# First expert's rows by 256-column products, and layer 0's mixer gate moved into its weights

### Which function is being tuned?

```python
def modulate(x, g, shift, scale):
    return rmsnorm(x, g) * (1 + scale) + shift

def ec_moe(h, w_router, w_gate, w_up, w_down):
    b, n, d = h.shape
    cap = EC_CAPACITY * n // N_EXPERTS                       # 64 rows per expert
    logits = jnp.einsum('bnd,de->ben', h, w_router, preferred_element_type=jnp.float32)
    aff = jax.nn.softmax(logits, axis=1)
    g, idx = lax.top_k(aff, cap)
    xs = jax.vmap(lambda hb, ib: hb[ib])(h, idx)
    a = jnp.einsum('becd,edf->becf', xs, w_gate)
    u = jnp.einsum('becd,edf->becf', xs, w_up)
    y = jnp.einsum('becf,efd->becd', jax.nn.silu(a) * u, w_down) * g[..., None].astype(h.dtype)
    return jax.vmap(lambda yb, ib: jnp.zeros((n, d), yb.dtype).at[ib.reshape(-1)].add(yb.reshape(-1, d)))(y, idx)

# layer 0:  x = x + g_m * (ox @ mla_w_out[m])          (latent attention, 8 heads)
# layer 1:  x = x + g_m * short_conv_mixer(hx, ...)
# both:     x = x + g_f * ec_moe(modulate(x, norm_ffn[i], sh_f, sc_f), router_w[i], ...)
```

### What was edited?

In both layers the rows of expert 0 are computed with the one-hot matrix as the stationary operand and the token rows as the moving one, 256 columns at a time (16 products for 64 before); ScalarE copies the two results to the tile `xs`, and four transposes turn them. Two products of 512 columns whose result nobody reads stand ahead. The products that find the row numbers of expert 0 (`first_slots`) move from the middle of its gate products to a place ahead of them. The chunk that lies aside is now number 3 (up, second half) and no longer number 4 (down, first half); its last 256 KB go to `xs`, and are loaded after the transposes. In layer 0 GpSimd multiplies the mixer's gate into the output weights, in sixteen operations on 128x512, and each step of the first tile's product waits for its own; VectorE's multiplication is gone.

```diff
...
@@ -186,7 +186,7 @@
         CONV_SLOT = {(1, 0): 6, (2, 0): 7, (0, 0): 8, (1, 1): 0, (2, 1): 1, (0, 1): 2}
         OUT_SLOT, HT1_SLOT, SUMS_SLOT = (6, 5), 3, 4
         CHUNKS = 6 * E
-        ASIDE = 4
+        ASIDE = 3
         RING = [n for n in range(CHUNKS) if n != ASIDE]
         PIECES = {RING[SLOTS]: 4, RING[SLOTS + 1]: 2, RING[SLOTS + 3]: 2}
         SPLIT = sorted(PIECES)
@@ -281,7 +281,7 @@
         xs, xsT, pick, tok_ids, y_s, hid = (view(small, n * BANK, BANK) for n in range(6))
         hidT = hid
-        aside = [(gate_mix[:, 0:BANK], gate_mix[:, BANK:D]), ada_part, (pick, tok_ids), (y_s, aff_room)]
+        aside = [(gate_mix[:, 0:BANK], gate_mix[:, BANK:D]), ada_part, (pick, tok_ids), (y_s, xs)]
         cond_in, vec_in, misc_in = sem("cond_in"), sem("vec_in"), sem("misc_in")
@@ -323,7 +323,7 @@
             "part_ok", "lg_done", "lg_neg", "lg_exp", "lg_aff", "affT_ps"))
         xn_st0, xn_st1 = layer_sems("xn_st0_", "xn_st1_")
         cst_ps, cst_ok, slots_f, slots_T, slots_ready = (sem(n) for n in ("cst_ps", "cst_ok", "slots_f", "slots_T", "slots_ready"))
-        count_in = sem("count_in")
+        count_in, xs_first = sem("count_in"), sem("xs_first")
         aside_in, tok_ok, pick_ok, silu_ok = sem("aside_in"), sem("tok_ok"), sem("pick_ok"), sem("silu_ok")
         (used, half_used, xs_in0, xs_in1, xs_T, xs_mod, hid_ok, hid_T, hidT_ok,
          y_ok, spread, added) = layer_sems(
@@ -540,10 +540,6 @@
                 sp.dma_start((gate_mix, ada_both, small[:, 2 * BANK:4 * BANK])[m], aside_rows(L)[:, m, :]).then_inc(aside_in, 16)
-            def load_aside_half(L):
-
-                sp.dma_start(aff_room, aside_rows(L)[:, 3, BANK:FF]).then_inc(aside_in, 16)
-
             def load_aside_rest(L):
                 sp.wait_ge(xn_st0[L], 16 * XT // 2)
...
@@ -1019,21 +1013,20 @@
             def mixer_out(L):
                 if L == 0:
-                    pe.wait_ge(mixw_in[0], 16)
                     pe.wait_ge(unit_added, UNITS)
                     pe.wait_ge(oT_ready, HEADS)
                 else:
-                    pe.wait_ge(w_scaled, 2 * KC)
+                    pe.wait_ge(w_scaled, 4 * KC)
                     pe.wait_ge(z_ready, KC - 1)
                 def product(t, h, ks):
                     if ks[0] == 0:
                         if t >= 2 and h == 0:
                             pe.wait_ge(sq, XT * L + t - 1)
-                        if L == 0 and t == 0 and h == 1:
-                            pe.wait_ge(out_half_in, 16)
                         if L == 1 and t == 2 and h == 0:
                             pe.wait_ge(z_ready, KC)
                     for k in ks:
+                        if L == 0 and t == 0:
+                            pe.wait_ge(w_scaled, h * KC + k + 1)
                         last = mm(PS[:, 2 * (t % 2) + h, :], mixT[L][:, k, t * P:(t + 1) * P], w_out[L][h][:, k, :],
                                   start=k == 0, stop=k == KC - 1)
                     if ks[-1] == KC - 1:
@@ -1086,13 +1079,32 @@
                     tr(row_at(t), aff[:, t, 0:1].to_broadcast([P, P]), ident).then_inc(affT_ps, 1)
                     tr(gates_at(t), aff[:, t, 0:E], ident).then_inc(affT_ps, 1)
+                def keep_clock(n):
+                    for _ in range(n):
+                        mm(PS[:, 2, :], ident, acc[:, 0, 0:BANK], start=True, stop=True)
+
                 def first_rows():
                     pe.wait_ge(slots_f, 4 * L + 1)
+                    for c in range(2):
+                        for t in range(XT):
+                            for h in range(2):
+                                lo = h * HALF + c * 2 * P
+                                last = mm(PS[64 * h:64 * h + 64, (2, 7)[c], 0:2 * P], one_hot_r[:, t, :], acc[:, t, lo:lo + 2 * P],
+                                          start=t == 0, stop=t == XT - 1)
+                        last.then_inc(slots_T, 1)
+
+                def first_slots():
+                    pe.wait_ge(slots_f, 4 * L + 2)
+                    pe.wait_ge(affT_sb, XT * (L + 1))
+                    for h in range(2):
+                        for t in range(XT):
+                            last = mm(PS[64 * h:64 * h + 64, 3, 0:E + 1], one_hot[:, t, :], aff[:, t, :], start=t == 0, stop=t == XT - 1)
+                    last.then_inc(slots_T, 1)
+
+                def first_T():
+                    pe.wait_ge(xs_first, 2 * (L + 1))
                     for q in range(4):
-                        for h in range(2):
-                            for t in range(XT):
-                                last = mm(PS[:, 7 if q else 2, q * P + h * CAP:q * P + (h + 1) * CAP], quarter(acc[:, t, :], 4 * h + q),
-                                          one_hot_r[:, t, :], start=t == 0, stop=t == XT - 1)
+                        last = tr(PS[:, 7 if q else 2, q * P:(q + 1) * P], quarter(xs, q), ident)
                         if q == 0 or q == 3:
                             last.then_inc(xs_T[L], 1)
@@ -1163,7 +1175,10 @@
                     ada_gate(PAIRS, 1).then_inc(ada_sum, 1)
                 else:
                     gate_half(1, gate_mix, GATE_BANK, 1).then_inc(gate_mm, 1)
+                keep_clock(2)
                 first_rows()
+                first_slots()
+                first_T()
             def experts(L):
                 def rows_T(e):
@@ -1175,14 +1190,6 @@
                     for q in range(4):
                         last = tr(PS[:, 3 if e == 1 else 2, q * P:(q + 1) * P], quarter(xs, q), ident)
                     last.then_inc(xs_T[L], 1)
-
-                def first_slots():
-
-                    pe.wait_ge(slots_f, 4 * L + 2)
-                    for h in range(2):
-                        for t in range(XT):
-                            last = mm(PS[64 * h:64 * h + 64, 7, 0:E + 1], one_hot[:, t, :], aff[:, t, :], start=t == 0, stop=t == XT - 1)
-                    last.then_inc(slots_T, 1)
                 def slots_turned():
@@ -1237,13 +1244,12 @@
                         pe.wait_ge(gate_rows, 2)
                     spread_tile(e, 2 * r)
-                pe.wait_ge(affT_sb, XT * (L + 1))
                 for e in range(E):
                     if e >= 1:
                         pe.wait_ge(xs_mod[L], e + 4)
                     if e >= 1:
                         pe.wait_ge(silu_ok, E * L + e)
-                    halves(0, xsT, 6 * e, first_slots if e == 0 else None)
+                    halves(0, xsT, 6 * e)
                     if e >= 1:
                         spread_first(e - 1, 0)
                         spread_tile(e - 1, 1)
@@ -1586,8 +1592,13 @@
                 store_xn(XT - 1)
             def experts(L):
-                act.wait_ge(slots_T, 3 * L + 1)
+                for c in range(2):
+                    act.wait_ge(slots_T, 5 * L + c + 1)
+                    f(xs[:, c * 2 * P:(c + 1) * 2 * P], PS[:, (2, 7)[c], 0:2 * P], ACT.Copy).then_inc(xs_first, 1)
+                act.wait_ge(slots_T, 5 * L + 3)
                 act.dma_start(y_s, aside_rows(L)[:, 3, 0:BANK]).then_inc(aside_in, 16)
+                act.wait_ge(xs_T[L], 2)
+                act.dma_start(xs, aside_rows(L)[:, 3, BANK:FF]).then_inc(aside_in, 16)
                 for e in range(E):
                     act.wait_ge(used[L], 6 * e + 2)
                     if e >= 1:
@@ -2046,10 +2057,8 @@
                     cols = slice(h * HALF, (h + 1) * HALF)
                     row, prod = acc[:, t, cols], PS[:, 2 * (t % 2) + h, :]
                     dve.wait_ge(mo_done[L], nth(t, h))
-                    if L == 0:
-                        own.link(v.tensor_tensor(prod, prod, gate_mix[:, cols], ALU.mult))
-                        if t == 0 and h == 0:
-                            dve.wait_ge(xres_in, 16)
+                    if L == 0 and t == 0 and h == 0:
+                        dve.wait_ge(xres_in, 16)
                     v.tensor_tensor(row, prod, row, ALU.add).then_inc(x_new[L], 1)
                 def root(t):
@@ -2099,7 +2108,6 @@
                     last.then_inc(slots_f, 1)
                     v.tensor_tensor(one_hot, rank.unsqueeze(2).to_broadcast([P, XT, CAP]),
                                     slot_iota.unsqueeze(1).to_broadcast([P, XT, CAP]), ALU.is_equal).then_inc(slots_f, 1)
-                    take_gates(XT - 2)
                     take_gates(XT - 1)
                 def best(n, r0, r1):
@@ -2173,6 +2181,7 @@
                 root(3)
                 gates(3)
                 count_own(2, row_at(2), tested)
+                take_gates(2)
                 weigh(3)
                 dve.wait_ge(lg_aff, XT * (L + 1))
                 count(3, 0, aff_rows, ALU.is_ge, xT)
@@ -2199,9 +2208,9 @@
                     v.tensor_tensor(gate_ffn, PS[:, GATE_BANK, :], gate_ffn, ALU.add)
                 modulate_first(L, range(1, 4))
                 best(1, 0, 1)
-                dve.wait_ge(slots_T, 3 * L + 1)
-                v.tensor_tensor(row_f[:, 0:1], PS[:, 7, E:E + 1], half_no, ALU.add)
```

(28 more changed lines are left out.)

### What did one profiled run look like?

One profiled execution on the slowest core, in us unless ns is written; L12 is line 12 of the kernel. 1 busy time (PEld: TensorE's weight loads), 2 busy tenths in 40 slices (PEclk: granted clock), 3 DMA queues, 4 the chain that ended last, 5 costly groups with the idle time before them and its releaser, 6 DMA issues.

```text
span 1565.5 us, 16516 instructions
## 1 busy us (share of the span) xinstructions
PE 1494.7 (95%) x6876; PEld 714.3 (46%) x6876; DVE 684.0 (44%) x1247; ACT 230.4 (15%) x416; POOL 79.2 (5%) x70
## 2 busy tenths in 40 slices
PE   7999999999899999999989999999999999999997
PEld 4555655554643333333223688854633333332332
DVE  2667777433643232323222778735522323232223
ACT  2134344323200000000000300014100000000000
POOL 0010010000000000000000033000010000000000
PEclk9999999999899999999999999999799999999999
DMA  9953211497689999999999922473799999999997
GB/s 322 377 189 117 95 67 54 189 381 323 229 328 428 427 427 425 428 426 427 427 428 427 387 80 108 163 281 116 277 397 427 425 427 427 426 426 427 427 427 302
DMA packets 70307, 504.53 MB, mean 322 GB/s; under 512 B 8303, under 2 KB 18894, under 8 KB 42330
## 3 DMA queue, kind: packets, MB, share of 16 engines
q1 hardware_dynamic: 66202, 490.37, 76.9%
q0 software_dynamic: 2592, 8.39, 1.4%
q10 hardware_dynamic: 1440, 4.72, 0.8%
HBM read 497.16 MB, written 6.29 MB: 322 GB/s over the span
## 4 chain that ended last, share of the span: by engine, by line
PE 72%; DMA 20%; DVE 6%; issue 1%; ACT 1%; SPq 1%; DVEq 0%; POOLq 0%; ACTq 0%
PE ps L1214 28%; DMA work<-in_exp_w_up_dram 12%; PE ps L1309 9%; PE ps L1037 7%; DMA ring<-in_exp_w_up_dram 6%; PE ps L1224 5%; PE ps L944 3%; PE ps L903 2%; PE ps L848 2%; PE ps L735 2%; PE ps L1094 2%; PE ps L844 2%; PE ps L907 1%; PE ps L930 1%; DMA ring<-in_ada_w_dram 1%; PE ps L1261 1%
## 5 line engine op out<-in xcount | busy, mean ns | idle before, releaser
L1214 PE MATMUL ps<-ring,small 128*64 128x512 f32 x1648 | 370.2, 597 | 13.5 <-DMA ring<-in_exp_w_gate_dram 8.7
L1214 PE MATMUL ps<-work,small 128*64 128x512 f32 x1392 | 314.9, 599 | 13.0 <-DMA work<-in_exp_w_gate_dram 10.5
L2244 DVE TENSOR_TENSOR work<-ps,work 128x1024 f32<-128x1024 f32 x120 | 141.3, 1220 | 302.8 <-PE ps L1224 302.8
L1214 PEld LDWEIGHTS ps<-ring,small 128*64 128x64 f32 x1648 | 117.0, 137 | 256.4 <-issue 223.3
L1214 PEld LDWEIGHTS ps<-work,small 128*64 128x64 f32 x1392 | 101.2, 138 | 216.9 <-issue 181.6
L1224 PE MATMUL ps<-small 64*128 64x512 f32 x480 | 127.4, 628 | 0.0
L2253 DVE TENSOR_TENSOR small<-small,ps 128x512 f32<-128x512 f32 x32 | 22.0, 686 | 150.5 <-issue 150.5
L1595 ACT ACTIVATE small<-ps 128x512 f32<-128x512 f32 x32 | 19.1, 597 | 462.9 <-PE ps L1214 462.9
L2435 POOL DMA_INDIRECT small<-xn_rows,row_no x30 | 28.8, 959 | 1013.1 <-PE ps L1176 666.0
L2262 DVE SCALAR_TENSOR_TENSOR small<-ps,gate_e,gate_ffn 128x512 f32<-128x512 f32 x32 | 24.0, 750 | 128.1 <-PE ps L1214 128.1
L1599 ACT ACTIVATE small<-ps 128x512 f32<-128x512 f32 x32 | 19.1, 597 | 345.7 <-PE ps L1261 345.7
(11 more groups left out here) (343 smaller groups left out, 1472.4 us busy)
## 6 DMA issues: line engine op xcount, KB each, us to landing
ring<-in_exp_w_down_dram SPq DMA_DIRECT2D x36, 2048.0 KB, 34.0
ring<-in_exp_w_up_dram SPq DMA_DIRECT2D x33, 2048.0 KB, 26.8
ring<-in_exp_w_gate_dram SPq DMA_DIRECT2D x31, 2048.0 KB, 34.9
work<-in_exp_w_gate_dram SPq DMA_DIRECT2D x29, 2048.0 KB, 33.0
work<-in_exp_w_up_dram SPq DMA_DIRECT2D x29, 2048.0 KB, 36.7
work<-in_exp_w_down_dram SPq DMA_DIRECT2D x26, 2048.0 KB, 28.0
ring<-in_ada_w_dram SPq DMA_DIRECT2D x34, 1024.0 KB, 7.8
ring<-in_ada_w_dram SPq DMA_DIRECT2D x4, 2048.0 KB, 7.6
```

What stands on the lines that cost most here:

```text
L1214: last = mm(PS[64 * h:64 * h + 64, bank, :], lhsT[:, m * P + 64 * j:m * P + 64 * j + 64], aside[m][h] if n == ASIDE else slot_rows[sl][:, ...
L2244: v.tensor_tensor(row, PS[:, b:b + 2, :], row, ALU.add).then_inc(added[L], 1)
```

### How long did it take before?

| what | value |
|---|---|
| time, median of 3 runs | 1564.23 us (1563.18 to 1564.41) |
| the profiled execution's own time | 1567.28 us |
| its span in the profile | 1565.5 us |
| TensorE busy (matmuls) | 1494.7 us, 95% of the span |
| VectorE, ScalarE, GpSimd busy | 684.0, 230.4, 79.2 us |
| chain that ended last | TensorE 72%, DMA 20%, VectorE 6% |
| DMA | 504.53 MB, mean 322 GB/s over the span |

### Did it help?

The edit saved 1.1% of the run time.

| | before | changed |
|---|---|---|
| time, median (lowest to highest) | 1563.97 us (1563.18 to 1564.41, 4 runs) | 1546.57 us (1545.15 to 1548.62, 4 runs) |
| ratio to before, 95% interval | | 0.989 (0.9873 to 0.9907) |
| the profiled execution's own time, its span | 1567.28 us, 1565.5 us | 1545.32 us, 1543.5 us |
| TensorE busy | 1494.7 us | 1470.4 us |
| GpSimd busy | 79.2 us | 98.6 us |

What follows compares the result with a forecast made beforehand. The prediction took expert-weight loads as the bound late in each layer, starting only when TensorE begins expert 0. Sum: 1564.2 - 9.5 (layer 0) - 8.5 (layer 1) + 5 (GpSimd gate) - 0.5 (tail) = 1550.7 us; predicted 1551, range 1544 to 1558.

Steps and rivals of the forecast that it cites:

- expert weights are the limit: Late in each layer (690 to 870 us): DMA share 1.01 at 425 GB/s; weight loads start only when TensorE begins expert 0.
- forecast 9.5: Layer 0: expert 0 starts 9 to 10 us earlier, so minus 9.5 us; idle products fit into a 2.08 us wait.
- the clock of 0.50 was what to win back: Ahead of expert 0, each layer: 15 us at clock 0.50; the new form should take about 4 us at full clock.
- Layer 1, forecast 8.5 us: Layer 1: the earlier start of expert 0 gives minus 8.5 us, with the clock already fallen before the idle products.
- the 1 to 2 us that the forecast gave the idle products: Layer 1, ahead of expert 0's rows: the two idle products cost 1 to 2 us because the clock has already fallen.
- GpSimd, at 1.60 us an operation: Layer 0's first mixer tile: sixteen gate operations end at about 364 us, so TensorE waits some 5 us on the path.
- the tail, behind the first tile: Layer 0, after the first tile: VectorE saves only 0.7 us, less 0.2 us for an earlier copy.

### Why was the prediction nearly right in its sum, and wrong in two steps?

Forecast was 1551 us (1544 to 1558), measured 1546.57 us.

The main cause of the outcome: ahead of expert 0 TensorE spent 15.2 us in each layer on 64 instructions whose stationary operand (the one that TensorE's weight loads read) is 128 columns of the token rows, read at a stride of four elements, at half clock. The transfers of the next expert weights wait for expert 0 to use its chunks, and in layer 0 the DMA engines were at 0.11 of their time in the last 6.9 us of that stretch. The new form, with the compact one-hot matrix as the stationary operand, needs 3.67 us for the same rows. What shows it: the old products, made without the stride and with two idle products ahead of them, took 7.36 us instead of 15.2 and the kernel 1546.28 us, the whole gain with nothing of the change but those idle products (the new form needs 7.88 us until its first chunk flows). The idle products alone gave 1564.17 us, the stride taken away alone 1557.8 us, against 1564.9 and 1564.7 us of the kernel before measured beside them. The new form without its idle products took 5.36 us for the rows, and the kernel 1548.08 us.

**That expert weights are the limit, so an earlier expert 0 is an earlier end.** Right. In layer 0 the stretch from expert 0's rows to layer 1's first mixer product shrank by 10.09 us (forecast 9.5), while from 690 to 870 us the DMA share was 1.01 in both kernels. The first load that waits for expert 0 was issued 8.13 us after its rows began instead of 17.14.

**That the clock of 0.50 was what to win back, and fewer, wider products do it.** The size was right, the reason only half, and that the size held is in part luck: the new form also takes the strided token rows off the stationary side, which the prediction did not count as a reason. With the clock kept ahead of the old products it was full for about their first 4.5 us and they still took 15.19 us; and 32 products of 128 columns in the new form, as many as the old, took 3.71 us, like the 16 of 256. With the strided stationary operand an instruction took 0.237 us, at the same pace at full and at half clock; with neighbouring columns it took 0.115 us at full clock and 0.19 us in a stretch mostly at half. The hint stood in the profile of the kernel before and was not read: in that stretch the weight loads were busy for 14.88 of 15.00 us, and each took 0.33 us where the other loads of 128 columns took 0.14 to 0.21. The Trainium skill says in "SBUF — State Buffer", section "Door 1: The DMA port swizzle", that consecutive accesses to one 16-byte line run at full bandwidth and each that crosses to a new line pays; every fourth float32 is a new line each time, and the load of 0.33 us against 0.19 without the stride agrees with it. The same note counts "4 fp32" as a stride that is free; read as a stride of four elements this is not what was measured here, and the measurement decides.

**Layer 1, forecast 8.5 us, got 7.17.** The step holds in kind and was 1.3 us too large. From the first mixer product to the rows layer 1 needs 73.68 us instead of 72.58, which is within the 1 to 2 us that the forecast gave the idle products. These products alone do not cost it: with the same two ahead of the old products without the stride, the clock was 1.00 from 1080 to 1088 us (0.79 in the changed kernel) and the stretch took 72.57 us. What was not foreseen is that the clock fell once more in the first chunk: the window from 1093 to 1108 us stands at 0.89, 3.3 us at half clock, which costs about 1.7 us. In the run with products of 128 columns that window stands at 1.00, and from layer 1's first mixer product to the end of the span it took 527.37 us instead of 529.05. Why the clock fell there in one run and not in the other is not shown.

**That GpSimd, at 1.60 us an operation, holds the first tile of layer 0 up by 5 us.** This is the step that failed. The operations took 1.27 us, 19.70 us together, and the first tile 16.34 us instead of 15.47: 0.87 us. The 1.60 us came from a stretch of layer 1 in which VectorE works beside GpSimd. The windows of the two stretches (length, busy time of TensorE's products and weight loads, VectorE, ScalarE and GpSimd, clock, DMA share, GB/s), first layer 1 in the kernel before, then layer 0 in the changed one, show VectorE at 5.90 of 6 us and at 0.53 of 10 us:

```profile
908.00:914.00 6.00, 6.00 (x29) 5.28 (x29) 5.90 (x5) 0.38 (x1) 6.00 (x5) 1.00 0.00 0
...
333.00:343.00 10.00, 9.27 (x48) 5.92 (x47) 0.53 (x2) 2.08 (x3) 9.51 (x8) 1.00 0.82 298
```

With nine multiplications of 128x512 put on VectorE in layer 0's stretch the operations took 1.71 us, all sixteen 23.81 us, and the tile 20.69 us, 5.2 us over the kernel before. So the forecast would have held for a VectorE at work, and VectorE was nearly idle there. This step was 4.1 us too dear, as much as the whole distance from the forecast sum of 1550.7 us to the measured time; the two others, 0.6 us too little in layer 0 and 1.3 us too much in layer 1, partly cancel. The Trainium skill names this in "GPSIMD Engine Reference", section "1. Specifications": GpSimd's SBUF interface is shared with VectorE, with contention from VectorE instructions that have two SBUF inputs. The added multiplications are such, and the runs agree.

**That the tail, behind the first tile, saves 0.7 us less 0.2.** Right: in layer 0 the time from the first mixer product to expert 0's rows changed by +0.30 us in all, which is +0.87 in the first tile and -0.57 behind it. With the gate back on VectorE the kernel took 1545.39 us (ratio to before 0.9872, 0.9847 to 0.9896), so the gate's move is worth nothing that can be measured.

With the measured sizes (layer 0 from the rows on, layer 1, and layer 0 up to the rows) the sum is 1564.0 - 10.1 - 7.2 + 0.3 = 1547.0 us.

### What carries over to other kernels?

Where the weight loads are busy for the whole of a stretch, look at how the stationary operand is read before looking at the clock: let an operand that lies in neighbouring columns be the stationary one. Here that was the one-hot matrix; the token rows became the moving operand, also in neighbouring columns, and the reordering was left to four transposes that took 0.75 us together. What a stride costs on the moving side no run here shows. In the old form a slow load and a low clock hid each other: either repair alone showed little (nothing measurable with the idle products ahead, 6.9 us with the stride gone) and both together showed all (18.4 us); try them together before giving one up. And take GpSimd's pace from a stretch with the same load on VectorE, since the same operation took 1.27 or 1.71 us.

### What was not expected of the hardware?

- The clock fell while TensorE had no gap at all: in the narrow strided products it went from 1.00 to 0.50 after about 4.5 us, with the products and the loads shown as busy throughout. Without the stride, at twice the pace, it stayed at 1.00. So "busy" in the profile was no sign here that the clock would hold.
- With a stationary operand of 64 neighbouring columns and 128 moving columns, 64 instructions took 3.71 us at full clock, 0.058 us each with their loads, where those with 128 neighbouring stationary columns and 64 moving ones took 0.115. They go in turn to two halves of the result's partitions; how much of the pace comes from that is open.
- Early stretches that the diff does not touch stood at clock 0.83 and 0.91 in the profile of before and at 1.00 in the one after, which moved everything behind them by 5 us. A difference between two profiles is to be split by such points before it is explained.
